# Causal halves left out of scores, weights and index scores, and one 2x256-column product in the first block's up map

### What does this kernel compute?

```python
    z = rmsnorm(h, norm2_w) @ mlp_w1          # 2048 -> 8192
    h = h + jnp.square(jax.nn.relu(z)) @ mlp_w2
...
        logits = jnp.einsum('thd,sd->ths', qi, k_idx, preferred_element_type=jnp.float32) * idx_scale
        score = jnp.einsum('th,ths->ts', wi.astype(jnp.float32) * w_scale, jax.nn.relu(logits))
        score = jnp.where(key_pos[None, :] <= qpos[:, None], score, -jnp.inf)
        _, sel = lax.top_k(score, topk)
        valid = sel <= qpos[:, None]
...
        s = jnp.where(valid[:, None, :], s, -jnp.inf)
        p = jax.nn.softmax(s, axis=-1).astype(c_kv.dtype)
...
        s_own = jnp.where((own_pos[None, :] <= qpos[:, None])[:, None, :], s_own, -jnp.inf)
        if n_sel == 0:
            p = jax.nn.softmax(s_own, axis=-1).astype(v.dtype)
            return jnp.einsum('thk,hkd->thd', p, v_own)
```

### Which lines change?

Scores, index scores, bias and weights of one head are packed in 384 columns: 128 for the first 128 tokens (keys 0 to 127) and 256 for the second. The products, evictions and softmax steps cover these alone; the output's second product covers the second 128 tokens. The up map of the first block's MLP calls `pair` with `wide`; ScalarE now copies the second half of each bank, VectorE adds it to the first, applies ReLU and square in one operation, and ScalarE's copy rounds the result.

```diff
+SEEN = (slice(0, P), slice(P, P + SEQ))
+TRI = P + SEQ
...
                                 if wide:
-                                    nc.tensor.matmul(o.rearrange("p (a n) -> p a n", a=2), hi, xa[:, c, :, 0:SEQ], start=opens and ci == 0, stop=False)
+                                    nc.tensor.matmul(o.rearrange("p (a n) -> p a n", a=2), hi, x, start=opens and ci == 0, stop=False)
                                     ins = nc.tensor.matmul(o[:, 0:SEQ], lo, x_hi, start=False, stop=closes and ci == 3)
...
             def mlp_up(g, i):
                 for q in range(2):
-                    pair(f.b0 + 2 * q, g * 32 + i * 4, f.t0 + 2 * q, g * 6 + i, from_xa(SEQ), SEQ)
+                    pair(f.b0 + 2 * q, g * 32 + i * 4, f.t0 + 2 * q, g * 6 + i, from_xa(SEQ), SEQ, wide=True)
...
                     for tb in range(2):
-                        ins = nc.tensor.matmul(step_bank(key)[:, tb * SEQ:(tb + 1) * SEQ], qi[r:r + IDX_D, j // 2, tb * P:tb * P + P],
-                                               kdup[r:r + IDX_D], start=True, stop=True)
+                        ins = nc.tensor.matmul(step_bank(key)[:, SEEN[tb]], qi[r:r + IDX_D, j // 2, tb * P:tb * P + P],
+                                               kdup[r:r + IDX_D, 0:P * tb + P], start=True, stop=True)
...
+            def transpose_seen(key, k):
+                bank_for_step(pe, key)
+                pe.wait_ge(pnorm, k + 1)
+                for n in range(3):
+                    ins = nc.tensor.transpose(step_bank(key)[:, n * P:n * P + P], sb_s[:, k % 2, n * P:n * P + P], ident[:])
+                done(ins)
+            def scores_seen(key, q, keys):
+                bank_for_step(pe, key)
+                for tb in range(2):
+                    ins = nc.tensor.matmul(step_bank(key)[:, SEEN[tb]], q[:, tb * P:tb * P + P], keys[:, 0:P * tb + P], start=True, stop=True)
+                done(ins)
+            def out_seen(key, k, values):
+                bank_for_step(pe, key)
+                o, p = step_bank(key), sb_pt[:, k % 2]
+                nc.tensor.matmul(o[:, 0:SEQ], values(0), p[:, 0:SEQ], start=True, stop=False)
+                done(nc.tensor.matmul(o[:, P:SEQ], values(1), p[:, SEQ:TRI], start=False, stop=True))
...
                     for u in range(2):
-                        wait_tile_taken(act, ts + u - 2, td)
-                        nc.scalar.activation(rt[:, u], tile_ps(ts + u, SEQ), ACT.Relu).then_inc(act_half, 1)
+                        copy(rt[:, u], ps[:, (ts + u) % BANKS, SEQ:2 * SEQ]).then_inc(side_copied, 1)
                     for u in range(2):
-                        n = g * 16 + i * 4 + (t + u + 1)
-                        act.wait_ge(act_half, n + HALVES["mlp"])
-                        nc.scalar.activation(xh[:, bass.ds(i * 4 + (t + u), 1), 0, 0:SEQ], rt[:, u:u + 1, :], ACT.Square).then_inc(xb_hi, 1)
+                        act.wait_ge(up_squared, g * 16 + i * 4 + (t + u + 1))
+                        copy(xh[:, bass.ds(i * 4 + (t + u), 1), 0, 0:SEQ], ut[:, u:u + 1, :]).then_inc(xb_hi, 1)
...
                     for u in range(2):
-                        n = g * 16 + i * 4 + (t + u + 1)
-                        dve.wait_ge(act_half, n + HALVES["mlp"])
-                        free(V.tensor_tensor(ut[:, u], rt[:, u], rt[:, u], ALU.mult), ts + u)
+                        dve.wait_ge(side_copied, g * 16 + i * 4 + (t + u + 1))
+                        free(V.tensor_tensor(rt[:, u], tile_ps(ts + u, SEQ), rt[:, u], ALU.add), ts + u)
                     for u in range(2):
                         wait_tile_taken(dve, ts + u, td)
+                        V.scalar_tensor_tensor(out=ut[:, u], in0=rt[:, u], scalar=0.0, in1=rt[:, u], op0=ALU.max, op1=ALU.mult).then_inc(up_squared, 1)
+                    for u in range(2):
+                        dve.wait_ge(up_squared, g * 16 + i * 4 + (t + u + 1))
                         dve.wait_ge(xb_hi, g * 16 + i * 4 + (XB["mlp"] + t + u + 1))
...
-                link(V.tensor_reduce(sm[:, 0:2], src, AX.X, ALU.max, negate=True))
+                for tb in range(2):
+                    ins = V.tensor_reduce(sm[:, tb:tb + 1], sb_s[:, k % 2, SEEN[tb]], AX.X, ALU.max, negate=True)
+                link(ins)
```

More of the change, by code:

```diff
@@ L239, in program @@
         w_tok = reg(8960, 2, IDX_H)
-        score, mbias = reg(8992, 2, SEQ), reg(9504, 2, SEQ)
+        score, mbias = reg(8992, TRI), reg(9504, TRI)
         uk, uv = reg(10528, H_DSA, 256), reg(12576, 2 * H_DSA, P)
@@ L243, in program @@
         vh = reg(14624, H_DSA * P), reg(19456, H_DSA * P)
-        hb = reg(15648, 512)
+        hb = reg(15648, TRI)
         sb_s = reg(16384, 2, 512)
         sb_pt = reg(17408, 2, 512)
-        dist, distc = reg(18432, 2, SEQ), reg(18944, 2, SEQ)
+        dist, distc = reg(18432, TRI), reg(18944, TRI)
         qm = reg(2048, 8, SEQ)
@@ L298, in program @@
         half_done, end_cols = sem("half_done"), sem("end_cols")
-        act_half = sem("act_half")
+        act_half, side_copied, up_squared = sem("act_half"), sem("side_copied"), sem("up_squared")
         re_sum, re_scaled, re_line, re_hi, re_lo, ff_half = sem("re_sum"), sem("re_scaled"), sem("re_line"), sem("re_hi"), sem("re_lo"), sem("ff_half")
@@ L333, in program @@
         DIAG = {"nf": 0, "l0": 1, "l1": 2, "l2": 3}
-        HALVES = {"r": 0, "mlp": 8, "ffn": 72}
+        HALVES = {"r": 0, "ffn": 8}
         TURNED = {"xT": 0, "n2T": 16, "nfT": 24, "l0T": 32, "l1T": 40}
@@ L553, in _, with before_token @@
             pool.dma_start(gw2, A["gate_w2"][0]).then_inc(gw_in, 16)
+            def before_token(dst, src, fill, tb):
+                return nc.gpsimd.affine_select(out=dst[:, SEEN[tb]], in_=src[:, SEEN[tb]], compare_op=ALU.is_ge, fill=fill, base=P * tb,
+                                               pattern=[[-1, P * tb + P]], channel_multiplier=1)
             def rows_of(col, value, first, last):
@@ L581, in _ @@
             for tb in range(2):
-                link(nc.gpsimd.iota(dist[:, tb], pattern=[[1, SEQ]], base=-P * tb, channel_multiplier=-1,
+                link(nc.gpsimd.iota(dist[:, SEEN[tb]], pattern=[[1, P * tb + P]], base=-P * tb, channel_multiplier=-1,
                                     allow_small_or_imprecise_dtypes=True))
-            nc.gpsimd.affine_select(out=distc[:], in_=dist[:], compare_op=ALU.is_ge, fill=-1e32, base=0,
-                                    pattern=[[P, 2], [-1, SEQ]], channel_multiplier=1).then_inc(dist_ready, 1)
+            for tb in range(2):
+                before_token(distc, dist, -1e32, tb).then_inc(dist_ready, 1)
             pool.dma_start(uk, A["w_uk_2"][0].rearrange("h p c -> p h c")).then_inc(uk_in, 16)
@@ L590, in _ @@
             pool.wait_ge(score_ready, 1)
-            nc.gpsimd.affine_select(out=score[:], in_=score[:], compare_op=ALU.is_ge, fill=LOW, base=0,
-                                    pattern=[[P, 2], [-1, SEQ]], channel_multiplier=1).then_inc(score_cut, 1)
+            for tb in range(2):
+                before_token(score, score, LOW, tb).then_inc(score_cut, 1)
             pool.wait_ge(sel_ready, 1)
-            nc.gpsimd.affine_select(out=mbias[:], in_=mbias[:], compare_op=ALU.is_ge, fill=NEG, base=0,
-                                    pattern=[[P, 2], [-1, SEQ]], channel_multiplier=1).then_inc(sel_cut, 1)
+            for tb in range(2):
+                before_token(mbias, mbias, NEG, tb).then_inc(sel_cut, 1)
             pool.wait_ge(oa_lo, 4)
@@ L654, in pair @@
                                 hi, lo = w_hi[:, p % CUT, w], w_lo[:, p % CUT, w]
-                                x_hi, x_lo = rhs(c)
+                                x = rhs(c)
+                                x_hi, x_lo = x[:, 0], x[:, 1]
                                 if wide:
-                                    nc.tensor.matmul(o.rearrange("p (a n) -> p a n", a=2), hi, xa[:, c, :, 0:SEQ], start=opens and ci == 0, stop=False)
+                                    nc.tensor.matmul(o.rearrange("p (a n) -> p a n", a=2), hi, x, start=opens and ci == 0, stop=False)
                                     ins = nc.tensor.matmul(o[:, 0:SEQ], lo, x_hi, start=False, stop=closes and ci == 3)
@@ L704, in from_tokens @@
             def from_tokens(c):
-                return xa[:, c, 0, X0:TOK], xa[:, c, 1, X0:TOK]
+                return xa[:, c, :, X0:TOK]
             def from_xa(n):
-                return lambda c: (xa[:, c, 0, 0:n], xa[:, c, 1, 0:n])
+                return lambda c: xa[:, c, :, 0:n]
             def from_xd(c):
-                return xd[:, c, 0, 0:LNC], xd[:, c, 1, 0:LNC]
+                return xd[:, c, :, 0:LNC]
             def from_xb(c):
-                return xb[:, c, 0, :], xb[:, c, 1, :]
+                return xb[:, c]
             def held(buf, c0=0):
@@ L725, in turned, with straight, run @@
                 return ready
-            def straight(phase, first, n_pairs, rhs, n, ready=None):
+            def straight(phase, first, n_pairs, rhs, n, ready=None, wide=False):
```

(107 more changed lines are left out.)

### Where does the old version spend its time?

How to read it: one execution, slowest core, us unless ns; L and a number is a source line. 1 busy time by engine, 2 the same in 40 slices (tenths; PEclk the granted TensorE clock), 3 DMA queues, 4 the chain that set the end, 5 groups by cost and what they waited for, 6 DMA issues and landing times.

```text
span 2623.8 us, 43919 instructions
## 1 busy us (share of the span) xinstructions
PE 2601.7 (99%) x17180; PEld 2372.3 (90%) x17180; DVE 1565.2 (60%) x2115; ACT 1194.2 (46%) x1603; POOL 26.6 (1%) x65
## 2 busy tenths in 40 slices
PE   9999999999999999999999999999999999999998
PEld 8999889889899899898999999988899988888886
DVE  5544855555555455565665566666866676666655
ACT  5543444444444344443444454445544444454442
POOL 1000000000000000000000000000000000000000
PEclk9999999999999999999999999999999999999999
DMA  7664556566565565574445555555576746777653
GB/s 252 176 177 123 165 188 178 191 184 185 193 192 181 189 187 188 167 226 129 129 161 161 161 192 178 192 200 168 144 196 177 192 165 200 186 186 192 192 185 120
DMA packets 467829, 468.79 MB, mean 179 GB/s; under 512 B 9294, under 2 KB 384190, under 8 KB 466910
## 3 DMA queue, kind: packets, MB, share of 16 engines
q1 hardware_dynamic: 465648, 459.31, 57.7%
q0 software_dynamic: 2064, 7.82, 0.9%
HBM read 464.93 MB, written 2.10 MB: 178 GB/s over the span
## 4 chain that ended last, share of the span: by engine, by line
PE 94%; DVE 3%; ACT 1%; DMA 1%; issue 1%; SPq 0%; DVEq 0%; ACTq 0%
PE ps L661 16%; PE ps L663 16%; PE ps L662 16%; PE ps L691 11%; PE ps L692 11%; PE ps L690 11%; PE ps L658 6%; PE ps L659 3%; DMA raw<-in_w_kv_mem 1%; DVE w_lo L2025 1%; PE ps L1061 1%; PE ps L751 0%; ACT w_hi L1387 0%; PE ps L1085 0%; PE ps L1176 0%
## 5 line engine op out<-in xcount | busy, mean ns | idle before, releaser
L2025 DVE TENSOR_TENSOR w_lo<-raw,w_hi 128x1024 fp32r<-128x1024 f32 (+1 forms) x876 | 1052.6, 1209 | 833.9 <-ACT w_hi L1387 831.7
L1387 ACT ACTIVATE w_hi<-raw 128x1024 fp32r<-128x1024 f32 (+1 forms) x876 | 908.4, 1046 | 969.5 <-PE ps L663 474.3
L661 PE MATMUL ps<-xa,w_hi 128*128 128x256 f32 (+2 forms) x3328 | 951.9, 286 | 1.4 <-DVE w_lo L2025 1.4
L663 PE MATMUL ps<-xa,w_lo 128*128 128x256 f32 (+2 forms) x3328 | 940.8, 283 | 0.0
L662 PE MATMUL ps<-xa,w_hi 128*128 128x256 f32 (+2 forms) x3328 | 936.4, 281 | 0.0
L661 PEld LDWEIGHTS ps<-xa,w_hi 128*128 128x128 f32 x3328 | 627.6, 189 | 12.6 <-issue 9.9
L662 PEld LDWEIGHTS ps<-xa,w_hi 128*128 128x128 f32 x3328 | 629.3, 189 | 1.9 <-issue 1.0
L663 PEld LDWEIGHTS ps<-xa,w_lo 128*128 128x128 f32 x3328 | 627.8, 189 | 0.0
L658 PE MATMUL ps<-xa,w_hi 128*128 128x512 f32 x704 | 246.4, 394 | 0.0
L692 PE MATMUL ps<-w_hi,xh 128*128 128x512 f32 x512 | 201.2, 393 | 0.0
L691 PE MATMUL ps<-w_lo,xh 128*128 128x512 f32 x512 | 201.0, 392 | 0.0
(11 more groups left out here) (349 smaller groups left out, 2531.1 us busy)
## 6 DMA issues: line engine op xcount, KB each, us to landing
raw<-in_mlp_w SPq DMA_DIRECT2D x128, 1024.0 KB
raw<-in_w_in SPq DMA_DIRECT2D x106, 1024.0 KB
raw<-in_w_ffn_in SPq DMA_DIRECT2D x176, 512.0 KB
raw<-in_w_ffn_out SPq DMA_DIRECT2D x40, 1024.0 KB
raw<-in_w_out SPq DMA_DIRECT2D x32, 1024.0 KB
raw<-in_w_o_dsa SPq DMA_DIRECT2D x8, 1024.0 KB
raw<-in_w_o_moba SPq DMA_DIRECT2D x8, 1024.0 KB
raw<-in_w_kv_mem SPq DMA_DIRECT2D x7, 1024.0 KB
```

Of the source, the lines that this page charges most:

```text
L661: nc.tensor.matmul(o, hi, x_hi, start=opens and ci == 0, stop=False)
L663: ins = nc.tensor.matmul(o, lo, x_hi, start=False, stop=closes and ci == 3)
L1387: return nc.scalar.activation(dst, src, ACT.Copy, **kw)
L2025: V.tensor_tensor(w_lo[:, ps_ % CUT, 0:n], raw[:, bs % RAW, n * half:n * half + n], w_hi[:, ps_ % CUT, 0:n].bitcast(F32), ALU.subtract).th ...
```

### What were the times without the change?

| | |
|---|---|
| time, median of 3 runs | 2626.83 us |
| the profiled execution's own time / its span | 2625.47 us / 2623.8 us |
| TensorE (PE) busy | 2601.7 us, 99% |
| weight loads (PEld) busy | 2372.3 us, 90% |
| VectorE (DVE) busy | 1565.2 us, 60% |
| ScalarE (ACT) busy | 1194.2 us, 46% |
| granted TensorE clock, mean | 0.999 |
| moved by DMA | 468.79 MB, mean 179 GB/s |

### Faster or slower?

Run time went down by 0.69%.

The changed kernel takes 2608.43 us (median of 4 runs, 2608.11 to 2609.42); the kernel before took 2626.94 us in 4 runs of the same session, so 18.5 us went. The ratio is 0.9931, with a 95% interval of 0.9919 to 0.9942. The runs of each kernel lie in two sets over 1 us apart (21 more runs of the kernel before: 12 from 2625.31 to 2625.97 us, 9 from 2627.03 to 2627.39), and as most of the four runs here lie in the upper set before and in the lower one after, lower against lower, 2625.84 against 2608.25 us, is the fairer figure: 17.6 us. The forecast was 2611 us, in a range of 2605 to 2617.

A forecast was written before the change was run, and what follows sets the result against it. The prediction took TensorE to bound the kernel, through how far apart its products start. Savings of 5 us (up map), 8 us (16 heads) and 3 us (index scores) summed to 16 us, giving 2611 us, range 2605 to 2617 us.

The forecast's parts named there:

- The up map, 5.1 us forecast: First block's MLP: one product fewer started in each of 1024 chunks, 0.005 us each, saves 5.1 us.
- The attention steps, 11 us forecast: Plain fp32 attention steps: scores, outputs and transposes save 8 us over 16 heads, the 16 index-score steps 3 us.
- The doubt about weight loads, 3 us: Short products might not get below the distance their weight loads need; some 3 us of the saving lost.
- The way to the other side, 26 us: Up map's longer eviction delays VectorE's weight rounding; TensorE waits 0.8 us at 32 tile pairs, ending at 2637 us; slower: 0.04.

The follow-up runs named there:

- its causal part alone: The changed kernel with the up map and its eviction put back to the old form: 2613.67 us, ratio 0.9953 against the kernel before.

### Why was the prediction right, and where it was off?

The change made the kernel 18.5 us faster (2626.94 to 2608.43 us; 17.5 us against the median of 21 more runs of the kernel before, 2625.96 us). The main cause is TensorE's own time in the plain fp32 steps of the attentions: with those products alone put back to full size, and everything that VectorE and ScalarE do left narrow, the kernel took 2621.26 us, 12.8 us more, of which 11.9 us lie in the stages with these steps. Most of the rest is the up map: with its wide form alone the kernel before went from 2625.96 to 2621.14 us.

- **What bounds the kernel.** The prediction took TensorE's starts as the only thing that counts, since 94% of the chain was its own work. That held: the chain is again 94% TensorE, and its four largest sums of waits on other engines are 4.0, 3.3, 2.0 and 1.8 us, as before but for 0.1 us.
- **The up map, 5.1 us forecast.** Per 128x128 weight tile the wide form, one product of 512 columns and one of 256, was priced at 0.350 us against 0.355 us for three of 256, as the last MLP already ran it. That held: each of the four groups went from 90.9 to 89.6 us, 5.1 us together. A sum of the durations in the records (282 + 281 + 283 ns against 394 + 279) would have promised 0.17 us a weight tile (a chunk) and 177 us in all; the records overlap, so only start to start counts. With the 512-column product split in two again the kernel took 2613.07 us, 4.6 us more: one product less, with its start and weight load together, is the gain. The Trainium skill, page "TensorE: Matmul & The Clock Gate", section "Back-to-back issue gap", puts a fixed 2.5 ns on top of each isolated product's columns; by it one start less would give an estimated 2.6 us over 1024 chunks. The trace shows twice that, 5.0 ns a chunk, and the measurement decides.
- **The attention steps, 11 us forecast.** Scores, outputs and index scores, with two of four instructions halved, were priced at 0.2 us each, a transpose left out at 0.1 us. Start to start scores gave 0.21, outputs 0.20, transposes 0.12 and index scores 0.21 us; stage by stage it was 11.8 us. The forecast was 0.8 us low because it rounded three of these terms, and their sum, down.
- **The doubt about weight loads, 3 us.** The prediction feared that products of 128 columns might be held back by their weight loads. They were not: scores went from 0.87 to 0.66 us where two of four instructions of about 0.22 us were halved. No loss came.
- **The way to the other side, 26 us from VectorE's longer eviction of the up map.** Nothing of it came. With the wide form and its eviction alone the kernel got 4.8 us faster, VectorE's busy time rose by only 9.7 us in the whole change (1565.2 to 1574.9), and the wide form shows 0.0 us of idle time ahead of its products.
- **What the forecast left out.** It put nothing on the stages outside these places, and one of them moved. The `o` map, the output projection of the two attentions, whose products the change leaves alone, went from 92.16 to 91.13 us from its first product to that of the next map. TensorE waits for nobody in it in either kernel; its 768 products start 118.7 ns apart on average instead of 120.0. The 91.13 us stand in the profiled executions of the three kernels with narrow attention products (the change, its causal part alone, and the one with the 512-column product split), the 92.16 us in the three without (the kernel before, the wide up map alone, full-size products put back). So it goes with the narrow products, seen in one execution of each kernel; by what way was not tried, and it stays open. And the stage with the memory attention lost 1.35 us to the clock in the profiled execution, as told below.

The two parts gave 16.9 us and the `o` map 1.0 us; small shifts elsewhere took back 0.5 us, which leaves 17.4 us, close to the 17.5 us against 21 runs of the kernel before. The 1.35 us of clock bring the difference of the profiled spans to 16.1 us. The 18.5 us stand against four runs of the kernel before whose median was 1 us higher. Of the 1.4 us by which 17.4 exceeds the 16 us forecast, most is the attention steps rounded down; the `o` map and the small shifts, neither of them foreseen, partly cancel.

### What carries over to other kernels?

Where one engine holds the chain, price a change by the distance of its starts, taken from a place in the same trace that already runs the new form, and never by the durations of overlapping records. Dropping columns that are masked away pays in full on that engine, down to 128 columns here, while the same trimming on engines that nobody waits for paid nothing. Joining two products into one with the same columns saves only what one product costs beyond its columns, here 5 ns in 355.

### What did the runs show of the hardware?

The granted TensorE clock fell to 1.2 GHz for some 3 us in the profiled execution of the changed kernel, behind a wait of 1.83 us for ScalarE in the memory attention, and in the kernel with the up map's wide form alone behind the same wait of 1.80 us; in the kernel before, the same wait of 1.80 us left it at 2.4 GHz. Busy time of TensorE and granted clock (1.00 is 2.4 GHz), first in the kernel before, then in the changed one (stretch, its length, busy, clock, DMA share, GB/s):

```profile
1814.00:1819.00 5.00, 3.20 (x26) 1.00 0.67 233
1819.00:1820.00 1.00, 0.84 (x7) 1.00 1.06 391
1820.00:1821.00 1.00, 1.00 (x11) 1.00 1.04 395
```

```profile
1797.00:1802.00 5.00, 3.17 (x26) 0.98 0.78 281
1802.00:1803.00 1.00, 0.98 (x6) 0.50 1.02 391
1803.00:1804.00 1.00, 1.00 (x7) 0.50 0.84 301
1804.00:1805.00 1.00, 1.00 (x6) 0.50 0.14 51
1805.00:1806.00 1.00, 1.00 (x10) 0.90 0.00 0
1806.00:1807.00 1.00, 1.00 (x11) 1.00 0.00 0
```

At the lower level the map's products of 258 columns start 0.214 us apart instead of 0.12, and the stage lost 1.35 us (1.55 us in the other kernel). All six profiled kernels have the wait; two show the fall, one with the narrow attention products and one without, and four do not. What decides between fall and no fall these runs do not show. The two executions with the fall took 2609.42 us (the changed kernel, whose three other runs took 2608.11 to 2608.62) and 2622.53 us (the wide form alone, of which seven of eleven runs took 2620.82 to 2621.23). So a single profiled execution can misstate a change by over a microsecond; here the spans differ by 16.1 us, and by 17.4 us without the 1.35 us of the clock. The Trainium skill, page "TensorE: Matmul & The Clock Gate", section "Part 1: The HAM clock gate", says that the throttled state is the default and that activity releases it. The trace agrees: with TensorE busy 1.00 in each row from 1803 us on, the granted clock went from 0.50 to 1.00 by 1806 us.
